# Two-layer hybrid backbone: the experts' steps reordered, the loads and the first modulation reworked, a ring of four row buffers

## The chip, the cores and the metric

The kernel runs on one core of a Trainium2 chip as one program. The metric is the device time of one execution in microseconds. The median of three runs before the change is 2327.03 us (2323.02 to 2341.6). The engines are PE (TensorE), DVE (VectorE), ACT (ScalarE), POOL (GpSimd) and SP (SyncE, which here only issues transfers and clears semaphores). They run on their own and meet only at semaphores.

## The reference

Two token groups, 128 context tokens and 256 latent ones (384 in all, width 1024), go through two layers. Each layer modulates and normalises its input, projects it once for three mixers (attention, a gated MLP, an RWKV scan), merges their outputs, and then does a mixture of experts:

```python
mod = jnp.dot(jax.nn.silu(cvec), P['mod_w'][l]) + P['mod_b'][l]
sh1, sc1, gt1, sh2, sc2, gt2 = jnp.split(mod[:, None, :], 6, axis=-1)
h = rms_norm(x, P['norm1_g'][l]) * (1 + sc1) + sh1
z = jnp.dot(h, P['w_in'][l])
...
x = x + gt1 * jnp.dot(merged, P['w_out'][l])
h2 = rms_norm(x, P['norm2_g'][l]) * (1 + sc2) + sh2
x = x + gt2 * moe(h2, P, l)
```

```python
_, idx = lax.top_k(scores + P['router_bias'][l].astype(jnp.float32), TOP_K)
...
hid = jax.nn.silu(jnp.einsum('nd,edf->nef', hf, P['exp_gate'][l])) * jnp.einsum('nd,edf->nef', hf, P['exp_up'][l])
routed = jnp.einsum('nef,efd->nd', hid * combine[..., None], P['exp_down'][l])
```

There are 64 experts of width 128, six per token, and a shared one of width 256. All is in float32; large products are split into a rounded high part and a low part and done in three passes.

## The kernel before

The order of the work is written out by hand, one list of instructions per engine, in a loop over the two layers. Weights come in tiles of 128 x 3072 floats (1536 KB).

**Beginning of the program.** SP issues the constants, X, six tiles of modulation weights (L472), the layer's vectors, rows and matrices (L481 to L484) and the first two weight chunks of the layer (L476), in that order on one queue. The six modulation tiles report in two lots of three. PE multiplies each tile (L1460) and turns the result around (L1468); ACT copies in between (L632); DVE takes the sum (L923). Only inside the layer loop do DVE add the bias and make the amplitude (L944 to L948), take three reciprocals of the norms' roots (L963), and ACT and DVE split the first weight chunk into W_hi (L455) and W_lo (L461). The first weight product (L1489) needs all of these. The second chunk is split behind the eight groups of the normalised input, which DVE scales (L954), ACT shifts and rounds (L643, L644) and DVE splits (L959). In the rows, ps is PSUM; arena, slot, h_room, branches and mat are areas of SBUF that several stages share, con the constants and vec a layer's vectors.

**Experts.** The router's choices are sorted into tiles of 64 rows, one expert each; 50 pairs of tiles are worked one after the other. Pair c holds expert c and, for 14 of the pairs, expert c + 50; in the other 36 the second half is an extra tile, for an expert that more than 64 tokens chose, and its weights are fetched on demand by ACT (L880), not at all where there is no such expert. `SEQ` is the order of the pairs; the 14 stand at places 0, 4, 8, 11, 15, 18, 22, 25, 29, 33, 36, 40, 43 and 47. The listed experts' weights go through a ring of six tiles that SP refills (L507) once the pair that used a place has done its down product. The first two places hold the shared expert until it is done.

Per pair, POOL gathers the tokens' rows (L578) into a ring of three; PE turns them around (L2108); ACT and DVE each copy half of the result (L870, L1388); PE does gate and up (L2121, both halves side by side in 128 x 64 tiles); ACT does the Silu (L898), DVE the product (L1401); PE turns the hidden rows (L2131), DVE copies them (L1410); PE does the down product (L2144, again 128 x 64); ACT and DVE each copy half of it (L876, L1394) into a ring of two, after waiting for the scatter that used the place before; POOL scatters it (L596).

```python
for i in range(PAIRS):
    gate_and_up(i)
    if i + 1 < PAIRS:
        turn_tokens(i + 1)
    if i:
        down(i - 1)
    turn_hidden(i)
```

**End of a layer.** SP reads the scattered rows back (L522) and issues the next layer's vectors, rows, matrices and first two chunks; DVE adds them up (L1420, L1422) and into X (L1427); PE turns the sums (L2162); ACT squares X (L617) and PE sums the squares (L1449); ACT takes the roots (L621). Then each engine waits for SP, which clears 42 semaphores, and branches back. The last layer does the same, and the output's transfer starts when X is complete.

## Time and profile before

The profiled execution took 2314.25 us, of which 2312.4 us are the span that the profile shows; the median of the three runs is 2327.03 us.

| engine | busy us | share of the span |
|---|---|---|
| PE matmul | 2053.9 | 89% |
| PE weight load | 1594.0 | 69% |
| DVE | 1125.8 | 49% |
| ACT | 745.1 | 32% |
| POOL | 332.8 | 14% |

| chain of waits, by line | share of the span |
|---|---|
| PE products of the mixers (L1489) | 41% |
| scatter of the experts' rows (y_rows) | 12% |
| PE gate and up (L2121) | 9% |
| PE down (L2144) | 5% |
| on-demand and modulation weights (h_room) | 2% |

The busy time of an engine is an average over stages with different limits, so the sections are better read one by one: the start, layer 0's mixers, its experts, the turn to layer 1, and the same again. The chain of waits follows back from the last instruction to whatever released each one.

### The profile page before, as it was taken

What the parts mean: (1) busy time and instruction counts of PE and PEld (TensorE: products, weight loads), DVE (VectorE), ACT (ScalarE), POOL (GpSimd) and SP (SyncE); (2) the same over time, 40 slices, a digit from 0 to 9 for tenths busy, and PEclk for the clock granted to TensorE, in tenths of its full rate; (3) what the DMA queues carried; (4) which work ended last, traced back from release to release, by engine and by line L of the source; (5) the groups of instructions that cost most, each with busy time, mean ns of one, the idle gap of its engine ahead of it and who ended that gap; (6) DMA issues with size and microseconds to landing.
All of it is one profiled execution on the core that took longest, in us unless ns stands there. A gap on an engine that the chain in (4) does not pass through costs nothing.

```text
span 2312.4 us, 51216 instructions
## 1 busy us (share of the span) xinstructions
PE 2053.9 (89%) x21418; PEld 1594.0 (69%) x21418; DVE 1125.8 (49%) x1795; ACT 745.1 (32%) x1264; POOL 332.8 (14%) x375
## 2 busy tenths in 40 slices
PE   4998888879998889999779988897899898999995
PEld 3996577759997555555479955786799774555554
DVE  2465577746545322222373765776553562222224
ACT  3333455533333112222143344563423231122121
POOL 0000032200000222222100001222000022232220
PEclk8999799989998999999889998999999989999998
DMA  8326410003334699999652364000133518989977
GB/s 322 120 110 223 185 62 9 3 28 132 115 137 164 227 371 345 347 347 349 239 213 91 126 255 165 4 8 3 70 131 128 211 56 324 355 334 348 347 284 290
DMA packets 69275, 438.06 MB, mean 189 GB/s; under 512 B 23856, under 2 KB 26800, under 8 KB 37424
## 3 DMA queue, kind: packets, MB, share of 16 engines
q1 hardware_dynamic: 37504, 381.94, 42.9%
q0 software_dynamic: 28800, 37.83, 5.0%
q10 hardware_dynamic: 2736, 14.94, 1.6%
q8 instruction: 173, 2.83, 0.5%
q14 instruction: 62, 0.51, 0.1%
HBM read 546.03 MB, written 57.93 MB: 261 GB/s over the span
## 4 chain that ended last, share of the span: by engine, by line
PE 63%; DMA 17%; DVE 11%; ACT 4%; issue 3%; SPq 0%; POOL 0%; ACTq 0%; DVEq 0%; POOLq 0%
PE ps L1489 41%; DMA y_rows<-arena,mat 12%; PE ps L2121 9%; PE ps L2144 5%; DMA h_room<-weights 2%; PE ps L2108 2%; PE ps L2040 2%; DMA slot<-weights 2%; DVE arena L1165 2%; DMA arena<-y_rows 1%; PE ps L2059 1%; DVE W_lo L461 1%; DVE arena L1151 1%; DVE arena L1033 1%; PE ps L2131 1%
## 5 line engine op out<-in xcount | busy, mean ns | idle before, releaser
L1489 PE MATMUL ps<-arena 64*64 64x64 f32 (+7 forms) x8896 | 338.5, 243 | 55.4 <-issue 17.4
L1489 PEld LDWEIGHTS ps<-arena 64*64 64x64 f32 (+3 forms) x8896 | 297.5, 142 | 98.3 <-issue 57.8
L2121 PE MATMUL ps<-arena 128*64 128x256 f32 x1408 | 271.1, 388 | 22.2 <-DMA h_room<-weights 18.5
L1489 PE MATMUL ps<-H_hi,W_lo 128*128 128x384 f32 x768 | 262.4, 342 | 25.0 <-DVE H_lo L959 22.8
L1489 PE MATMUL ps<-H_lo,W_hi 128*128 128x384 f32 x768 | 261.0, 340 | 0.0
L1489 PE MATMUL ps<-H_hi,W_hi 128*128 128x384 f32 x768 | 260.9, 340 | 0.0
L461 DVE TENSOR_TENSOR W_lo<-slot,W_hi 128x3072 fp32r<-128x3072 f32 x52 | 174.6, 3358 | 125.4 <-ACT W_hi L455 124.9
L2121 PEld LDWEIGHTS ps<-arena 128*64 128x64 f32 x1408 | 156.7, 139 | 101.6 <-issue 25.2
L455 ACT ACTIVATE W_hi<-slot 128x3072 fp32r<-128x3072 f32 x52 | 144.3, 2775 | 247.2 <-PE ps L1489 193.2
L562 POOL TENSOR_TENSOR arena<-arena,con 128x256 f32<-128x256 f32 x144 | 106.7, 741 | 712.3 <-ACT arena L766 561.4
L1394 DVE COPY arena<-ps 128x512 f32<-128x512 f32 x100 | 69.2, 692 | 261.0 <-DMA y_rows<-arena,mat 201.9
L2121 PE MATMUL ps<-h_room,arena 128*64 128x256 f32 x768 | 181.5, 391 | 0.0
L1489 PEld LDWEIGHTS ps<-H_hi,W_lo 128*128 128x128 f32 x768 | 145.5, 189 | 28.4 <-DVE W_lo L461 27.3
L1401 DVE SCALAR_TENSOR_TENSOR mat<-mat,ps 128x128 f32<-128x128 f32 x100 | 34.7, 347 | 240.5 <-ACT mat L898 240.4
L2144 PE MATMUL ps<-arena,mat 128*64 128x512 f32 x352 | 140.3, 609 | 11.8 <-DVE mat L1410 11.8
L876 ACT ACTIVATE arena<-ps 128x512 f32<-128x512 f32 x100 | 59.7, 597 | 276.9 <-DMA y_rows<-arena,mat 212.6
L596 POOL DMA_INDIRECT y_rows<-arena,mat x100 | 100.5, 1005 | 324.9 <-DVE arena L1394 283.5
L1489 PEld LDWEIGHTS ps<-H_lo,W_hi 128*128 128x128 f32 x768 | 145.4, 189 | 0.1
L1489 PEld LDWEIGHTS ps<-H_hi,W_hi 128*128 128x128 f32 x768 | 145.3, 189 | 0.0
L578 POOL DMA_INDIRECT arena<-h_rows,mat x100 | 101.7, 1017 | 211.4 <-PE ps L2108 187.8
L2121 PE MATMUL ps<-slot,arena 128*64 128x256 f32 x640 | 124.9, 383 | 0.0
L2108 PEld LDWEIGHTS ps<-con,arena 128*128 128x128 f32 x800 | 85.9, 141 | 38.7 <-issue 38.7
(290 smaller groups left out, 3691.1 us busy)
## 6 DMA issues: line engine op xcount, KB each, us to landing
slot<-weights SPq DMA_DIRECT2D x130, 1536.0 KB, 7.6
arena<-weights SPq DMA_DIRECT2D x92, 1536.0 KB, 10.2
h_room<-weights ACTq DMA_DIRECT2D x48, 1536.0 KB
branches<-weights ACTq DMA_DIRECT2D x24, 1536.0 KB
arena<-y_rows SPq DMA_DIRECT2D x8, 1536.0 KB, 18.8
slot<-y_rows SPq DMA_DIRECT2D x4, 1536.0 KB, 8.1
mat<-params SPq DMA_DIRECT2D x3, 1664.0 KB, 12.3
h_room<-weights SPq DMA_DIRECT2D x2, 1536.0 KB, 27.2
```

What stands on the lines that cost most here:

```text
L455: do(eng.activation(W_hi[m % 2][:, :], w, ACT.Copy), hi_ready)
L461: do(eng.tensor_tensor(W_lo[m % 2][:, :], slot[n % SLOTS][:, :], W_hi[m % 2][:, :].bitcast(F32), ALU.subtract), slot_taken[n % SLOTS], n / ...
L562: do(eng.tensor_tensor(BL[:, g, :].rearrange("p (u t) -> p u t", u=4), GB[:, 4 * g:4 * g + 4, :], con[:, None, m:m + HALF_P].to_broadcast( ...
L578: eng.indirect_dma_start(ROWS_IN[i % X_RING], None, h2_dram, bass.IndirectOffsetOnAxis(from_row[:, c:c + 1], 0), bounds_check=T - 1, oob_i ...
L596: eng.indirect_dma_start(y_dram, bass.IndirectOffsetOnAxis(to_row[:, c:c + 1], 0), YO[:, i % 2, :], None, bounds_check=T * TOP_K - 1, oob_ ...
L876: eng.activation(YO[:, i % 2, 0:512], ps[:, 6, :], ACT.Copy).then_inc(yo_act, 1)
L1165: do(eng.tensor_tensor(XG4, XG4, step, ALU.subtract), inv_ready)
L1394: eng.tensor_copy(YO[:, i % 2, 512:1024], ps[:, 7, :]).then_inc(yo_dve, 1)
L1489: mm = eng.matmul(*args, **kw)
L2108: mm = eng.transpose(ps[:, k // 4, (k % 4) * P:(k % 4 + 1) * P], ROWS_IN[i % X_RING][:, k * P:(k + 1) * P], ident)
L2121: mm = eng.matmul(ps[o, 2 + i % 2, 0:256], XT[:, i % 2, k, o], w[h][0][:, k * 256:(k + 1) * 256], start=(k == 0), stop=(k == KD - 1))
L2144: mm = eng.matmul(ps[o, 6 + q, :], hidT[:, i % 2, o], w[h][0][:, 2 * D + q * 512:2 * D + (q + 1) * 512], start=True, stop=True)
```

## The change

It does three things.

In the experts' loop, PE does down of the pair before directly behind gate and up, then turns the hidden rows, and turns tokens two pairs ahead instead of one; ACT and DVE follow. The gathered rows have a ring of four, the down products a ring of three. The 14 pairs with two listed experts stand at places 0, 1, 6, 10, 14, 18, 22, 26, 30, 34, 38, 42, 46 and 49.

At the beginning, SP loads only the first 146 of 2678 columns of the constants ahead of X; the first weight chunk goes ahead of the last two modulation tiles; the second chunk comes right behind the vectors, ahead of the rest of the constants, the rows and the matrices. Each modulation tile has its own semaphore. ACT's and DVE's split of the first chunk, two of the three reciprocals and the modulation with its amplitude stand ahead of the layer loop, and for the next layer at the end of the layer, ahead of the branch.

Engine order of PE in the expert loop, before (L2121 gate and up, L2108 turning tokens, L2144 down, L2131 turning hidden rows):

```order
L2121 MATMUL ps<-arena 64x256 x16
L2108 MATMUL ps<-con,arena 128x128 x8
L2144 MATMUL ps<-slot,mat 64x512
L2144 MATMUL ps<-h_room,mat 64x512
L2144 MATMUL ps<-slot,mat 64x512
L2144 MATMUL ps<-h_room,mat 64x512
L2131 MATMUL ps<-con,mat 128x128
L2121 MATMUL ps<-arena 64x256
```

The same on PE in the change, the first two pairs of the loop and the start of the third (L2158 gate and up, L2145 turning tokens, L2181 down, L2168 turning hidden rows):

```order
L2158 MATMUL ps<-arena 64x256 x16
L2145 MATMUL ps<-con,arena 128x128 x8
L2168 MATMUL ps<-con,mat 128x128
L2138 ISA
L2145 MATMUL ps<-con,arena 128x128 x8
L2158 MATMUL ps<-arena 64x256 x16
L2181 MATMUL ps<-arena,mat 64x512 x4
L2168 MATMUL ps<-con,mat 128x128
L2145 MATMUL ps<-con,arena 128x128 x8
L2158 MATMUL ps<-slot,arena 64x256
```

Turning tokens moved from between gate and up and down to a place behind turning hidden rows; the first pair turns two pairs' tokens.

SP's transfers at the beginning, before:

```order
L467 DMA con<-consts 128x2678
L468 DMA X<-xT 128x8x384
L472 DMA arena<-weights 128x3072 x4
L472 DMA h_room<-weights 128x3072 x2
L481 DMA vec<-params 128x142
L483 DMA row<-rows 128x576
L484 DMA mat<-params 128x3328
L476 DMA slot<-weights 128x3072 x2
```

And in the change:

```order
L472 DMA con<-consts 128x146
L473 DMA X<-xT 128x8x384
L484 DMA arena<-weights 128x3072 x4
L477 DMA slot<-weights 128x3072
L484 DMA h_room<-weights 128x3072 x2
L488 DMA vec<-params 128x142
L477 DMA slot<-weights 128x3072
L501 DMA con<-consts 128x2532
L496 DMA row<-rows 128x576
L497 DMA mat<-params 128x3328
```

Most of the constants moved behind the second weight chunk, and the first chunk moved ahead of the last two modulation tiles.

DVE's order at the end of a layer, before (L1420 and L1422 add the experts' rows, L1427 adds them to X):

```order
L1427 SCALAR_TENSOR_TENSOR X<-ps,mod,X 128x128 x8
L1420 TENSOR_TENSOR arena<-arena 128x1024 x3
L1422 TENSOR_TENSOR arena<-arena 128x1024
L1427 SCALAR_TENSOR_TENSOR X<-ps,mod,X 128x128 x16
L434 REGISTER_ALU
```

And in the change (L1460 adds to X, L946 takes the reciprocal, L466 makes W_lo):

```order
L1460 SCALAR_TENSOR_TENSOR X<-ps,mod,X 128x128 x8
L955 TENSOR_TENSOR mod<-next_mod,vec 128x36
L949 TENSOR_SCALAR amp<-mod 128x16
L950 TENSOR_TENSOR amp<-amp,vec 128x16
L946 RECIPROCAL arena<-arena 128x128
L1460 SCALAR_TENSOR_TENSOR X<-ps,mod,X 128x128 x8
L466 TENSOR_TENSOR W_lo_54<-slot,W_hi_52 128x3072
L946 RECIPROCAL arena<-arena 128x128
L439 REGISTER_ALU
```

Six instructions of the next layer stand ahead of the branch now, four of them ahead of the last addition to X.

The diff, cut:

```diff
-    if _i * _both // PAIRS != (_i - 1) * _both // PAIRS or _i == 0:
+    if _i < 2 or (_i >= 4 and (_i - 2) * (_both - 2) // (PAIRS - 2) != (_i - 3) * (_both - 2) // (PAIRS - 2)) or _i == PAIRS - 1:
-W_RING, X_RING = 6, 3
+W_RING, X_RING = 6, 4
...
-        ROWS_IN = [at(o, D) for o in (12112, 1920, 2944)]
+        ROWS_IN = [at(o, D) for o in (12112, D, 2 * D, 3 * D)]
-        YO = at(6992, 2, D)
+        YO = [at(o, D) for o in (6992, 6992 + D, 0)]
+        Y_RING = len(YO)
...
             for i in range(MOD_A):
                 n = DEPTH * N_CHUNKS + 1 + i
-                eng.dma_start(first_mod[i], weights[n:n + 1, :, :].rearrange("l p n -> (l p) n"))\
-                    .then_inc(first_landed if i < MOD_A // 2 else y_written, 16)
+                if i == 4:
+                    fill(0, 0, 0)
+                eng.dma_start(first_mod[i], weights[n:n + 1, :, :].rearrange("l p n -> (l p) n")).then_inc(ring_landed[i], 16)
...
+            begin(0, 0)
+            eng.dma_start(con[:, CON_FIRST:N_CON], consts[:, CON_FIRST:N_CON]).then_inc(once_moved, 16)
+            rest(0, 0)
+            eng.wait_ge(first_filled, MOD_A + 1)
...
# ACT
+                if c == 3:
+                    round_hi(eng, do, 0)
...
-                    if i >= 2:
-                        eng.wait_ge(y_sent[i % 2], layer * (8 * PAIRS) + 16 * (i // 2))
-                    eng.activation(YO[:, i % 2, 0:512], ps[:, 6, :], ACT.Copy).then_inc(yo_act, 1)
+                    if i >= Y_RING:
+                        eng.wait_ge(y_sent[i % Y_RING], sent_of(layer, i))
+                    eng.activation(YO[i % Y_RING][:, 0:512], ps[:, 6, :], ACT.Copy).then_inc(yo_act, 1)
...
                 root(do, 0)
+                eng.wait_ge(back_filled, 2)
+                round_hi(eng, do, 0)
                 squares(do, 2, True)
...
# DVE, ahead of the loop
+            do = InOrder(eng, norm_ready)
             eng.wait_ge(const_landed, 32)
+            for t in range(NT - 1):
+                reciprocal_of_root(do, t, norm_ready)
+            take_lo(eng, do, 0)
             eng.wait_ge(first_filled, MOD_A + 1)
             eng.tensor_copy(next_mod[:, :, :], ...).then_inc(first_filled, 1)
             eng.wait_ge(first_filled, MOD_A + 2)
+            first_modulation(do, norm_ready)
...
# DVE, a pair of the loop
-                    if i + 1 < PAIRS:
-                        turned(i + 1)
-                    if i:
-                        out_half(i - 1)
+                    if i == 0:
+                        turned(1)
                     eng.wait_ge(ht_filled, i + 1)
                     if i >= 2:
                         eng.wait_ge(dn_filled, i - 1)
                     eng.tensor_copy(hidT[:, i % 2, :], ps[:, 4 + i % 2, 0:P]).then_inc(ht_ready, 1)
+                    if i:
+                        out_half(i - 1)
+                    if i + 2 < PAIRS:
+                        turned(i + 2)
...
# DVE, end of a layer
                 residual_rows(1)
+                first_modulation(do, norm_ready)
+                reciprocal_of_root(do, 0, norm_ready)
                 residual_rows(2)
+                take_lo(eng, do, 0)
+                for t in range(1, NT - 1):
+                    reciprocal_of_root(do, t, norm_ready)
                 depart(eng, layer)
...
# PE
             for c in range(MOD_A):
-                if c == MOD_A // 2:
-                    eng.wait_ge(y_written, 16 * (MOD_A // 2))
+                eng.wait_ge(ring_landed[c], 16)
...
                 for i in range(PAIRS):
                     gate_and_up(i)
-                    if i + 1 < PAIRS:
-                        turn_tokens(i + 1)
                     if i:
                         down(i - 1)
+                    else:
+                        turn_tokens(1)
                     turn_hidden(i)
+                    if i + 2 < PAIRS:
+                        turn_tokens(i + 2)
```

## Rows read from the trace of the kernel before

**Rows 1.** Busy per stage: window, length, engines (instructions), PEclk, DMA share, GB/s.
```profile
773.00:1133.40 360.40, 341.54 (x2442) 187.29 (x2442) 94.43 (x199) 71.74 (x149) 98.23 (x97) 0.98 0.87 335
```

**Rows 2.** Chain of waits, first 70 us: start, us, what it waited on.
```profile
5.54 28.83 DMA h_room<-weights
...
40.38 1.43 PE ps L1460 x16
...
50.11 3.37 DVE W_lo L461
...
69.03 1.13 PE ps L1489 x5
```

**Rows 3.** PE's timeline, a pair: start, us, line, shapes [idle before <-releaser].
```profile
893.46 3.67 PE L2121 MATMUL ps<-arena 128*64 128x256 f32 x32
897.06 1.09 PE L2108 MATMUL ps<-con,arena 128*128 128x128 f32 x8
898.08 0.64 PE L2144 MATMUL ps<-arena,mat 128*64 128x512 f32 x1
...
899.95 0.33 PE L2131 MATMUL ps<-con,mat 128*128 128x128 f32 x1
900.21 0.43 PE L2121 MATMUL ps<-arena 128*64 128x256 f32 x1
```

**Rows 4.** PE's timeline, first two gate and up of layer 0.
```profile
773.01 3.67 PE L2121 MATMUL ps<-arena 128*64 128x256 f32 x32 [0.93 <-ACT arena L870]
...
786.41 0.66 PE L2121 MATMUL ps<-arena 128*64 128x256 f32 x1 [8.60 <-DMA h_room<-weights]
```

**Rows 5.** PE's timeline, first two and last gate and up of layer 1.
```profile
1906.13 3.67 PE L2121 MATMUL ps<-arena 128*64 128x256 f32 x32 [0.93 <-ACT arena L870]
...
1919.98 0.66 PE L2121 MATMUL ps<-arena 128*64 128x256 f32 x1 [9.04 <-DMA h_room<-weights]
...
2255.53 0.43 PE L2121 MATMUL ps<-arena 128*64 128x256 f32 x1
```

**Rows 6.** PE's timeline, the last pair of layer 0.
```profile
1124.93 0.43 PE L2121 MATMUL ps<-arena 128*64 128x256 f32 x1
...
1128.44 0.59 PE L2144 MATMUL ps<-arena,mat 128*64 128x512 f32 x1
...
1130.26 0.33 PE L2131 MATMUL ps<-con,mat 128*128 128x128 f32 x1
```

**Rows 7.** What waited for the scattered rows (us, times), and the scatters' landing.
```profile
  ACT arena L876: 212.6, 53
...
DMA to landing us min/median/max: 2.5/11.1/23.5
```

**Rows 8.** DMA queues in layer 0's expert loop: packets, MB, share of 16 engines.
```profile
q0 software_dynamic: 14256, 18.77, 15.4%
q10 hardware_dynamic: 720, 7.86, 5.1%
```

**Rows 9.** Busy per stage, columns as above, two stretches of layer 0's expert loop.
```profile
810.00:840.00 30.00, 26.20 (x185) 15.65 (x181) 5.15 (x12) 3.82 (x9) 6.09 (x6) 0.94 1.01 420
893.00:1043.00 150.00, 150.00 (x1091) 82.01 (x1091) 43.32 (x90) 32.97 (x67) 45.55 (x45) 1.00 0.91 343
```

**Rows 10.** DVE's timeline at the beginning.
```profile
43.36 0.20 DVE L923 COPY next_mod<-ps 128x36 f32<-128x36 f32 x1 [43.36 <-PE ps L1468]
```

**Rows 11.** DVE's timeline at the turn from layer 0 to layer 1.
```profile
1170.47 3.05 DVE L1427 SCALAR_TENSOR_TENSOR X<-ps,mod,X 128x128 f32<-128x128 f32 x8 [1.33 <-PE ps L2162]
1176.84 0.20 DVE L948 TENSOR_TENSOR mod<-next_mod,vec 128x36 f32<-128x36 f32 x1 [3.32 <-issue]
...
1177.49 2.93 DVE L963 RECIPROCAL arena<-arena 128x128 f32<-128x128 f32 x3
```

**Rows 12.** PE's timeline around a wait for extra weights.
```profile
825.78 0.40 PE L2121 MATMUL ps<-arena 128*64 128x256 f32 x1 [1.83 <-DMA branches<-weights]
...
831.07 1.09 PE L2108 MATMUL ps<-con,arena 128*128 128x128 f32 x8
```

More of the change, by code:

```diff
@@ L102 @@
 ROW, N_ROW = offsets([("sgu_b", 512), ("router_b", N_EXP)])
[L103 to L104 removed]
+CON, N_CON = offsets([("ones", P), ("cvec", KD * 2), ("sel", 2), ("heads", P), ("rot", P), ("cos", LAT), ("sin", LAT), ("ident", P), ("spread", P),
+                      ("causal", 4 * P), ("level", 12 * HALF_P), ("eye", HALF_P), ("iota", P), ("tok", 2 * NT * TOP_K)])
+CON_FIRST = CON["heads"]
 PAD = 388
@@ L318, in program @@
         csil_ready = sem("csil_ready")
-        first_landed, first_filled = sem("first_landed"), sem("first_filled")
-        y_written = sem("y_written")
+        first_filled = sem("first_filled")
+        once_moved = sem("once_moved")
         xg_landed = [sem(f"xg{i}_landed") for i in range(X_RING)]
-        y_sent = [sem(f"y{i}_sent") for i in range(2)]
+        y_sent = [sem(f"y{i}_sent") for i in range(Y_RING)]
         arrived = sem("arrived")
@@ L392, in program, with sent_of @@
         half = [slice(0, HD), slice(HD, P)]
+        def sent_of(layer, i):
+            return layer * (16 * len(range(i % Y_RING, PAIRS, Y_RING))) + 16 * (i // Y_RING)
         def first_half(n):
@@ L454, in round_hi @@
                 eng.wait_ge(parts_used, m - 1)
-            do(eng.activation(W_hi[m % 2][:, :], w, ACT.Copy), hi_ready)
+            do(eng.activation(W_hi[m % 2][:, :], w, ACT.Copy), hi_ready, m + 1)
         def take_lo(eng, do, m):
@@ L477, in fill, with rest @@
                               .rearrange("l p n -> (l p) n")).then_inc(slot_filled[s], 16)
+            for i in range(MOD_A):
+                n = DEPTH * N_CHUNKS + 1 + i
+                if i == 4:
+                    fill(0, 0, 0)
+                eng.dma_start(first_mod[i], weights[n:n + 1, :, :].rearrange("l p n -> (l p) n")).then_inc(ring_landed[i], 16)
             def begin(layer, extra):
                 eng.dma_start(vec[:, :], params[bass.ds(layer + extra, 1), :, N_MAT:N_MAT + N_VEC]
-                              .rearrange("l p n -> (l p) n")).then_inc(par_landed, 16)
+                              .rearrange("l p n -> (l p) n")).then_inc(vec_landed, 16)
+                if extra:
+                    fill(layer, 0, N_CHUNKS)
+                fill(layer, 1, extra * N_CHUNKS + 1)
+            def rest(layer, extra):
                 eng.dma_start(row[:, :], rows[bass.ds(layer + extra, 1), :].to_broadcast([P, N_ROW])).then_inc(par_landed, 16)
@@ L485, in begin @@
                               .rearrange("l p n -> (l p) n")).then_inc(par_landed, 16)
-                for s in range(SLOTS):
-                    fill(layer, s, extra * N_CHUNKS + s)
             begin(0, 0)
+            eng.dma_start(con[:, CON_FIRST:N_CON], consts[:, CON_FIRST:N_CON]).then_inc(once_moved, 16)
+            rest(0, 0)
+            eng.wait_ge(first_filled, MOD_A + 1)
+            for s in ring_landed:
+                eng.sem_clear(s)
             with eng.Fori(0, depth) as layer:
@@ L517, in _ @@
                 eng.wait_ge(dn_filled, PAIRS)
-                for i in range(2):
-                    eng.wait_ge(y_sent[i], layer * (8 * PAIRS) + 8 * PAIRS)
+                for i in range(PAIRS, PAIRS + Y_RING):
+                    eng.wait_ge(y_sent[i % Y_RING], sent_of(layer, i))
                 y_rows = y_dram.rearrange("(t p x) d -> t p (x d)", t=NT, p=P)
@@ L525, in _ @@
                 begin(layer, 1)
+                rest(layer, 1)
                 eng.wait_ge(arrived, 4 * layer + 4)
@@ L959, in lo_of @@
                     do(eng.tensor_tensor(H_lo[:, k, :], H[:, k, :], H_hi[:, k, :].bitcast(F32), ALU.subtract), ready)
-                for t in range(NT):
-                    eng.wait_ge(root_ready, t + 1)
-                    do(eng.reciprocal(RS1[:, tokens_of(t)], RS1[:, tokens_of(t)]))
+                reciprocal_of_root(do, NT - 1, None)
                 for k in range(KD + 2):
```

83 lines of the change are left out of this document (43 added, 40 removed).

## The prediction

> **What bounds the kernel now.** I read the busy time by stage first. The two expert loops take some 360 us of a span of 2312.4, and in them PE is busy for 341.54 of 360.40 us at a granted clock of 0.98, while the DMA engines are at 0.87 [rows 1]. So PE sets the pace there, with the transfers close behind. Next the chain of waits at the program's start: it is one transfer until 34.4, then PE, DVE and ACT in turns, until the second weight chunk's product starts at 69.03 [rows 2]. Then PE's timeline in the loop. There the reader should see a fixed period: gate and up at 893.46, turning the next tokens at 897.06, down at 898.08, turning the hidden rows at 899.95, and the next gate and up at 900.21, which is 6.75 us per pair with no gap [rows 3]. And at each loop's start a hole: the first gate and up stands at 773.01, the second at 786.41 after 8.60 us of waiting for an expert's weights that are fetched on demand [rows 4]; layer 1 has the same [rows 5].
>
> **The pair of the loop.** The change puts down behind gate and up, and turning tokens behind turning hidden rows. The first two work in 128x64 tiles, the other two in 128x128. Now the tile shape changes four times per pair, then twice. The last pair, which has no tokens left to turn, already runs the new sequence: gate and up to down takes 1128.44 - 1124.93 = 3.51, down to hidden 1130.26 - 1128.44 = 1.82 [rows 6]. In the usual pair gate and up to tokens is 3.60, tokens to down 1.02, down to hidden 1.87, hidden to gate and up 0.26 [rows 3]. In the new one hidden to tokens has no row. I bound it by the eighth part of eight turns that take 1.02, 0.13, and by today's 0.26, and take 0.13, since it too is one turn followed by another of its shape. Tokens to gate and up I price like tokens to down, 1.02. Sum 3.51 + 1.82 + 0.13 + 1.02 = 6.48, so 0.27 less per pair (0.14 by the other end).
>
> What covers the rest of the pair: ACT and DVE get their work about a pair earlier, because tokens are turned two pairs ahead. The Silu and the product that the hidden rows need now have down's 1.8 us as cover, where they had tokens and down; the last pair shows that this is enough, as nothing is idle before its hidden rows [rows 6]. POOL's two issues per pair stay; its gathers run one place further ahead.
>
> **The write-back.** ACT and DVE empty the down product into a ring of two places and wait there for the scatter: ACT alone 212.6 us in 53 waits, with a median of 11.1 us from issue to landing and 23.5 at most [rows 7]. With two places a scatter has two pairs, 13.5 us, less some 1.5 for the copy and the issue; with three it has 3 x 6.48 = 19.4 less the same. So nearly all landings fit, and those at the top do not.
>
> **The start of each loop.** The new order puts two pairs whose four tiles are all loaded ahead in the first two places, so the pair that needs the first extra tile is the third. I leave that tile's landing where it is: the third pair then starts where the second starts now, 13.40 us after the first in layer 0 and 13.85 in layer 1 [rows 4, 5]. After it come 47 pairs.
>
> Layer 0 now: 1124.93 - 773.01 = 351.9, which is 13.4 + 48 x 6.75 + 14.4 of stalls [rows 4, 6]. Layer 1: 2255.53 - 1906.13 = 349.4, with 11.5 of stalls [rows 5]. What of the stalls stays? Layer 0 fetches five extra tiles (7.86 MB, of 1536 KB each) [rows 8]; layer 1 stalls less. The fourth of layer 0 becomes tighter: it takes the place of the first, whose pair comes one later, while its own pair stays the sixth. And up to the 16th pair some 17 listed tiles, 5 extra ones and 15 pairs' rows (18.77 MB / 50 each) are wanted, 40.2 MB; at the 420 GB/s of the dense stretch that is 96 us [rows 8, 9], about what PE takes for them. So I take 8 us in layer 0 and 3 in layer 1, between none and today's 14.4 and 11.5.
> - Layer 0: 13.4 + 47 x 6.48 + 8 = 326.0, so 25.9 less.
> - Layer 1: 13.85 + 304.6 + 3 = 321.4, so 28.0 less.
>
> **The program's beginning.** Today the last three modulation chunks wait for one common landing at 34.4; then PE and ACT work through them until DVE's copy at 43.36 [rows 2, 10]. With a semaphore each, only the last chunk's work stands behind its landing: from 40.38 to 43.36, 3.0 us, or 4.4 if PE runs at the lower of its clocks, as I expect between loads 4 us apart. The queue ahead of that chunk loses most of the constants and gains one weight tile, some 0.3 MB more net, 0.7 us. Copy at 35.1 + 4.4 = 39.5 instead of 43.36: 3.9 less. Two of the three reciprocals (2.93 / 3 = 0.98 each) and the subtraction that makes W_lo (3.37) move ahead of it, under the loads [rows 2, 11]: 5.3 less. Together 9.2 until the second chunk's product at 69.03, since DVE's and ACT's sequence up to it is otherwise the same. The bounds: 5.3 if the copy moves not at all, 10.6 at the full clock. The rest of the constants, the rows and the matrices are loaded later; DVE asks for them behind the second chunk's split, and 3.3 MB at the rate of the start, 28.8 us for some 12 MB, are there about 9 us behind the second chunk.
>
> **The turn between the layers.** The three small operations (0.65), the reciprocals and the W_lo subtraction move in front of the loop's turn, but on the same engine, DVE. Only the idle 1.33 ahead of its last residual [rows 11] is filled, and the reciprocal there has to wait 0.5 for ACT's root. So 0.65 + 0.98 of work leave the stretch behind the turn, and 0.65 + 0.5 + 0.98 - 1.33 = 0.8 appear as a later last residual: 0.8 less, if the turn keeps its 3.32 us behind DVE's last instruction [rows 11]. If the turn comes from something that ends earlier, it would be up to 4 less; if ACT's added rounding delays its roots, nothing. At the program's end there is no next layer, and the same 0.83 delays the output's transfer: 0.8 more.
>
> **The sum.** -25.9 - 28.0 - 9.2 - 0.8 + 0.8 = -63.1. The profiled execution took 2314.25, which gives 2251. It lies 0.55% under the median of the runs, 2327.03, and I carry the difference over: 2264.
>
> **Rivals.**
> 1. **The transfers set the pace, not PE.** A steady pair moves 343 GB/s x 6.75 us = 2.32 MB [rows 9]. If that rate is the most this mix of rows and tiles gives, the pair stays at 6.75 whatever PE does, and only the holes shrink: 13.4 + 317.3 + 8 = 338.7 and 13.85 + 317.3 + 3 = 334.1, so 13.2 and 15.3 less; with the start 37.7, which is 2289. For it: the DMA engines show 0.91 in that stretch. Against it: 420 GB/s over 30 us in the same loop. The Trainium skill, DMA: Bandwidth & Descriptors, section Where 436 GB/s comes from, puts the limit of transfers between HBM and SBUF at about 358 GB/s per core. By that rule the 40.2 MB of the dense start would need 112 us, some 7 us more than I allow, and the time would be about 2271, an estimate. The trace does not agree, with 420 GB/s [rows 9]. Chance 0.13.
> 2. **The hole slides along.** The pair that needs the first extra tile comes later, but two more listed tiles are wanted before it, so all loads come later by a pair and stalls stay at today's 14.4 and 11.5; the pair saves only 0.14. Then 13.4 + 6.6 + 47 x 6.61 + 14.4 = 345.1 and 13.85 + 6.6 + 310.7 + 11.5 = 342.7, so 6.8 and 6.7 less; with the start and its lower bound 5.3 it is 19 less, 2308. Against it: one loop's hole ends with a landing, not with a queue behind it. Chance 0.04.
> 3. **Slower: PE waits a little in every pair and its clock falls.** After 1.83 us of waiting gate and up at 825.78 took 5.29 until the next tokens instead of 3.60 [rows 12], and the granted clock of that stretch is 0.94 where it is 1.00 later on [rows 9]: part of the block ran at the lower of the two levels, 1.2 and not 2.4 GHz. A pair that waits that long loses 3.5 us. If the tighter ring did this to 18 of the 100 pairs, the whole gain were gone; at 30 of them it is 42 slower, 2369. For it: the transfers have less slack than before. Against it: in the stretch of 22 pairs from 893 to 1043 none waits [rows 9]. Chance 0.03.
>
> **How the numbers follow.** Forecast 2264 with 0.80. Its own range: with no stalls, a turn 4 less and a start 10.6 less it is 63 + 11 + 3 + 1.4 = 79 less, 2248; with the pair at 6.61 and today's stalls 63 - 12 - 15 - 4 = 32 less, 2295, though both at once are not likely. I take 2242 to 2290, which holds rival 1 and the spread of the runs. One per cent, about what a measurement of this kernel can tell from no change, is 23 us. Faster by more than that: forecast and rival 1, 0.93. Within it: rival 2, 0.04. Slower: rival 3, 0.03.
>
> **What would show it.** PE's starts in a steady pair: 6.48 apart, with tokens directly ahead of gate and up; 6.75 would make the tile shapes worthless. First to third gate and up of each loop: 13 to 14 us. ACT's waits for the scatter: a small part of 212.6. DVE's first copy near 39.5 and the second chunk's product near 60. DVE's first operation of layer 1 still some 3.3 us behind its last. It is wrong if the DMA engines stand at 1.0 throughout the loop with PE waiting for weights, or if the granted clock in the loop falls under 0.95.

## The result, and the profile after

The change takes 2310.16 us (median of 14 runs, 2294.98 to 2319.63) where the kernel before takes 2328.36 (14 runs, 2320.45 to 2341.6). The ratio is 0.9911, with a 95% interval of 0.9892 to 0.9929: 21 us less by the ratio, 18 by the two medians. I had forecast 63 less, and the range of 2242 to 2290 does not hold the result. The profiled execution after took 2305.87 us, of which 2304.1 are its span, 8.3 less than the span before. The two profiles, stretch by stretch:

| stretch | before | after | change | forecast |
|---|---|---|---|---|
| start to the second chunk's product | 69.03 | 62.50 | -6.5 | -9.2 |
| from there to layer 0's first gate and up | 703.98 | 712.82 | +8.8 | 0 |
| layer 0's loop, first to last gate and up | 351.92 | 347.56 | -4.4 | -25.9 |
| from there to layer 1's second W_lo split | 73.74 | 77.89 | +4.2 | -0.8 |
| from there to layer 1's first gate and up | 707.46 | 707.83 | +0.4 | 0 |
| layer 1's loop | 349.40 | 339.13 | -10.3 | -28.0 |
| last gate and up to the end | 56.87 | 56.37 | -0.5 | +0.8 |

One pair of profiles is a rough measure of the loops. In a second profile of each kernel they take 344.1 and 341.7 us after, and 356.1 and 353.7 before; on the means of the two profiles the loops gain 8.2 and 11.1 us.

The steady pair, PE's timeline after, answers [rows 3]:

```profile
984.62 0.33 PE L2168 MATMUL ps<-con,mat 128*128 128x128 f32 x1
984.79 1.04 PE L2145 MATMUL ps<-con,arena 128*128 128x128 f32 x8
985.76 0.43 PE L2158 MATMUL ps<-arena 128*64 128x256 f32 x1
...
989.26 0.59 PE L2181 MATMUL ps<-arena,mat 128*64 128x512 f32 x1
...
991.08 0.33 PE L2168 MATMUL ps<-con,mat 128*128 128x128 f32 x1
```

Hidden to tokens 0.17, tokens to gate and up 0.97, gate and up to down 3.50, down to hidden 1.82: 6.46 in all, as the four terms of the forecast said (0.13, 1.02, 3.51, 1.82). But not every pair is steady. The same timeline 60 us earlier:

```profile
919.16 0.61 PE L2181 MATMUL ps<-slot,mat 128*64 128x512 f32 x1 [0.46 <-DVE arena L1425]
...
923.65 1.56 PE L2145 MATMUL ps<-con,arena 128*128 128x128 f32 x8 [2.30 <-DMA arena<-h_rows,mat]
925.14 0.69 PE L2158 MATMUL ps<-arena 128*64 128x256 f32 x1
```

Down waits for DVE, which waits for a scatter; then turning tokens waits for a gather; then gate and up runs its first products at 0.69 us, where the steady pair shows 0.43. Counted over layer 0's loop (what PE waited for: total, times, longest), and the gathers of the whole program from issue to landing:

```profile
PE ps L2145 <- DMA arena<-h_rows,mat: 13.1, 8, 2.3
PE ps L2158 <- DMA h_room<-weights: 5.3, 1, 5.3
PE ps L2181 <- DVE arena L1425: 4.4, 6, 1.6
```

```profile
DMA to landing us min/median/max: 3.6/19.3/35.2
```

Before, no wait for a gather appears in PE's loop, and gathers landed in a median of 11.6 us. But rows held the old loop too: after the second pair most of what PE waited for there was DVE's copy of the hidden rows, which stood behind a copy that waited for a scatter. In layer 0 of the kernel before:

```profile
PE ps L2144 <- DVE mat L1410: 6.6, 5, 2.0
```

In its layer 1 it is 6.7 us in 6 waits, and no other wait of PE is left there behind the second pair. The scatters' landing went from 11.1 [rows 7] to 16.0. The waits that [rows 7] shows (212.6 in 53) are still 182.5 in 41. The 32 pairs from the 17th to the 49th of layer 0, the later pairs from here on, take 6.93 us on average, before 6.81. The busy time by stage, columns as in [rows 1], for layer 0's loop and for a steady stretch of it:

```profile
775.32:1135.00 359.68, 331.37 (x2442) 189.87 (x2442) 95.52 (x199) 73.41 (x151) 100.61 (x98) 0.98 0.88 335
985.00:1050.00 65.00, 65.00 (x496) 37.92 (x495) 19.48 (x41) 14.56 (x30) 20.25 (x20) 1.00 0.95 358
```

The DMA engines are not full by their mean share, 0.88 and 0.95, and yet the rows come late. That is the question of the experiments.

### The profile page after: what moved, and what is told of

It is laid out like the page before. It is cut to its first block, busy times and chain, and to the rows that moved or that the text cites. A ratio compares the mean times of both kernels' runs of the same rounds, so it can differ in the third digit from the quotient of the medians.

```text
span 2304.1 us, 51223 instructions
## 1 busy us (share of the span) xinstructions
PE 2042.7 (89%) x21418; PEld 1605.7 (70%) x21418; DVE 1130.7 (49%) x1801; ACT 748.0 (32%) x1265; POOL 320.9 (14%) x377
## 4 chain that ended last, share of the span: by engine, by line
PE 54%; DMA 19%; DVE 13%; ACT 4%; issue 4%; PEld 3%; POOL 1%; SPq 0%; PEldq 0%; DVEq 0%; POOLq 0%; ACTq 0%
PE ps L1525 38%; DMA arena<-h_rows,mat 9%; PE ps L2158 8%; DMA y_rows<-arena,mat 6%; PE ps L2181 4%; PEld ps L1525 3%; PE ps L2145 2%; DMA slot<-weights 2%; DVE arena L1196 2%; DMA arena<-y_rows 1%; DMA h_room<-weights 1%; DVE W_lo L466 1%; DVE arena L1182 1%; DVE X L1460 1%; ACT arena L664 1%
## 5 line engine op out<-in xcount | busy, mean ns | idle before, releaser
L1525 PE MATMUL ps<-arena 64*64 64x64 f32 (+7 forms) x8896 | 337.1, 242 | 56.2 <-issue 18.4
L2158 PE MATMUL ps<-arena 128*64 128x256 f32 x1408 | 260.0, 385 | 7.2 <-DMA h_room<-weights 5.3
L466 DVE TENSOR_TENSOR W_lo<-slot,W_hi 128x3072 fp32r<-128x3072 f32 x53 | 178.0, 3359 | 139.5 <-ACT W_hi L460 139.1
L2158 PEld LDWEIGHTS ps<-arena 128*64 128x64 f32 x1408 | 150.9, 138 | 86.8 <-issue 18.4
L580 POOL TENSOR_TENSOR arena<-arena,con 128x256 f32<-128x256 f32 x144 | 92.9, 645 | 734.0 <-ACT arena L786 571.4
L2158 PE MATMUL ps<-h_room,arena 128*64 128x256 f32 x768 | 182.5, 392 | 0.0
L896 ACT ACTIVATE arena<-ps 128x512 f32<-128x512 f32 x100 | 59.8, 598 | 272.4 <-DMA y_rows<-arena,mat 182.5
L2181 PE MATMUL ps<-arena,mat 128*64 128x512 f32 x352 | 132.1, 594 | 8.9 <-DVE arena L1425 8.9
L2158 PE MATMUL ps<-slot,arena 128*64 128x256 f32 x640 | 135.4, 388 | 0.0
L2145 PE MATMUL ps<-con,arena 128*128 128x128 f32 x800 | 105.9, 275 | 30.0 <-DMA arena<-h_rows,mat 28.3
L1425 DVE COPY arena<-ps 128x512 f32<-128x512 f32 x100 | 68.6, 686 | 111.2 <-DMA y_rows<-arena,mat 106.9
L2145 PEld LDWEIGHTS ps<-con,arena 128*128 128x128 f32 x800 | 89.9, 141 | 36.4 <-DMA arena<-h_rows,mat 32.6
```

The lines of the kernel that those rows point to most:

```text
L466: do(eng.tensor_tensor(W_lo[m % 2][:, :], slot[n % SLOTS][:, :], W_hi[m % 2][:, :].bitcast(F32), ALU.subtract), slot_taken[n % SLOTS], n / ...
L580: do(eng.tensor_tensor(BL[:, g, :].rearrange("p (u t) -> p u t", u=4), GB[:, 4 * g:4 * g + 4, :], con[:, None, m:m + HALF_P].to_broadcast( ...
L896: eng.activation(YO[i % Y_RING][:, 0:512], ps[:, 6, :], ACT.Copy).then_inc(yo_act, 1)
L1425: eng.tensor_copy(YO[i % Y_RING][:, 512:1024], ps[:, 7, :]).then_inc(yo_dve, 1)
L1525: mm = eng.matmul(*args, **kw)
L2145: mm = eng.transpose(ps[:, k // 4, (k % 4) * P:(k % 4 + 1) * P], ROWS_IN[i % X_RING][:, k * P:(k + 1) * P], ident)
```

## The experiments

Theory **pace**: transfers, in some resource that the mean share doesn't show, need about as long per pair as PE. Rival **lead**: the rows are only issued too late for their longer landing. Ratios are against the kernel before.

### Which part gave the gain: the loop or the beginning

One kernel puts the old loop on the new beginning, the other the new loop on the old beginning.

```diff
 # old_loop (after, with the loop of before: order, pairs' places, rings)
-W_RING, X_RING = 6, 4
+W_RING, X_RING = 6, 3
 # old_start (before, with the loop of after): the reverse
```

> The kernel after, with the experts' loop of before (order of the steps, order of the pairs, rings of three and two); the beginning and the layers' turn stay new. If the first 170 us and the turn are worth what they show in the two traces (6.8 us gained at 170 us, lost again by 511 us; the turn 4 us longer), it is 2 to 6 us slower than before (ratio 1.001 to 1.003) and the loops take 352 and 349 us as before. If the beginning keeps the 9.2 us that I predicted, it is 9 us faster (0.996).

> The kernel before, with the experts' loop of after (order of the steps, order of the pairs, rings of four and three); beginning and turn stay old. If the whole gain comes from the loops and the turn costs 4 us, it is faster than the kernel after: 20 to 26 us under before (0.989 to 0.991). If the new beginning helps the loop too, it is 10 us under before (0.996).

The old loop on the new beginning takes 2324.48 us (0.997, 0.9941 to 0.9999), with loops of 352.1 and 350.5 us. The new loop on the old beginning takes 2310.8 (0.9918, 0.9891 to 0.9944), with loops of 347.1 and 343.4. So the beginning with its turn is worth about 7 us (by the interval 0 to 14) and the loop about 19 (13 to 25). By the one pair of profiles the beginning should have been worth less than nothing; the last experiment tells why it isn't.

### Lead or pace

```diff
 # five_rows
-W_RING, X_RING = 6, 4
+W_RING, X_RING = 6, 5
-ROWS_IN = [at(o, D) for o in (12112, D, 2 * D, 3 * D)]
+ROWS_IN = [at(o, D) for o in (12112, D, 2 * D, 3 * D)] + [branches[:, SLOT_W:SLOT_W + D]]
 # half_gate
-for k in range(KD):
+for k in range(0, KD, 2):
```

> The kernel after with a ring of five gathered row buffers (the fifth in an area that is free in the loop), so each gather may start one pair, 6.5 us, earlier. Theory 'lead': the gathers land 15 to 25 us after their issue only because they queue up behind weight tiles, and one more pair of lead covers it; PE's waits ahead of turning tokens vanish, 20 to 35 us less than after (ratio 0.976 to 0.982 against before). Theory 'pace': rows and weights together fill the transfers' share of a pair, so the backlog just grows by one more transfer; PE's loop stays at 340 to 350 us and the time within 5 us of after, with gathers landing 20 to 30 us after issue.

> The kernel after, with gate and up taking only every second of the eight blocks of the contraction: 8 instead of 16 products per pair, all transfers unchanged. PE's pair would be about 6.46 - 1.75 = 4.7 us, the loop of 49 pairs some 240 us if PE set the pace. Theory 'pace': the loops stay at 320 to 345 us, and what they then take is the floor of the transfers. Theory 'lead': the loops fall to 260 to 290 us.

With five buffers the time is 2302.74 us (0.9906, 0.9877 to 0.9935), no different from after. The loops take 344.8 and 341.5, the gathers land in a median of 19.2 us (theory pace expected 20 to 30), and PE's waits have mostly changed their place, from the gathers to the scatters; in layer 0's loop:

```profile
PE ps L2181 <- DVE arena L1425: 11.8, 5, 6.7
...
PE ps L2145 <- DMA arena<-h_rows,mat: 2.0, 2, 1.7
```

The kernel half_gate leaves out half the products of gate and up, so PE's free pair is 4.73 us, and yet the loops take 332.7 and 327.1 (2269.3 us in its one run): 15 and 12 us less than after, not 85. What PE waits for there, layer 0:

```profile
PE ps L2181 <- DVE arena L1425: 35.5, 19, 5.1
PE ps L2145 <- DMA arena<-h_rows,mat: 28.3, 17, 3.2
PE ps L2158 <- DMA h_room<-weights: 5.7, 1, 5.7
```

Nearly all of it is rows, in both directions (DVE's L1425 copies down's result and waits for a scatter); weights are waited for once. So a longer lead for the gathers is no cure, and the transfers need 6.5 to 6.7 us per pair (mean of the later pairs), however fast PE is. The scatters' ring was not lengthened, so for them lead is not excluded by this pair of runs. The 6.5 to 6.7 lie above PE's new 6.46 and just under the old 6.75, so the old order could show less of it.

### Which transfers, and where

The last but one scatter of layer 0 runs without company. The starts of its 4 KB packets, read from the trace's list of packets:

```
1131.84  8 rows     1132.00  8     1132.16  8     1132.31  8     1132.47  1     1132.62  1     1132.78  1
```

Thirty-five rows go out in waves of eight, 0.16 us apart, and then three alone. I read this as eight DMA engines that carry the 35 rows, one of them seven; the trace does not name the engine of a packet. The Trainium skill, DMA: Bandwidth & Descriptors, section The descriptor swizzle, says the same of a 128-partition transfer: partitions 0 to 63 on engines 0 to 7, and on each engine four neighbours and the four that lie 32 further on. The trace's seven fit it: rows 0 to 31 are four for each of engines 0 to 7, and rows 32 to 34 all belong to engine 0. An expert's tokens fill the first rows of a half tile, so with 36 tokens (the mean, 384 x 6 / 64) engine 0 has eight rows and the seven others four; in 36 of 50 pairs the other half is an extra tile, mostly empty. Weights, whose tiles fill all 128 rows, cost the mean engine 5.07 us per pair: 78.5% of a steady pair, by the DMA queues of that stretch (packets, MB, share of 16 engines):

```profile
q1 hardware_dynamic: 1802, 19.66, 78.5%
q0 software_dynamic: 2954, 3.54, 15.7%
```

The rows are 1.0 us of the mean engine (15.7%), but up to 2 x 8 x 0.16 = 2.56 of the fullest, an estimate for 36 tokens: 7.6 us, above PE's 6.46, while the mean stays under 1. Four kernels test it. The first swaps the halves in every second pair that has one listed expert, the second does so with half the gate and up products left out, the third shortens the packets of the weights, the fourth spreads an expert's tokens over the rows of its half.

```diff
 # swapped_halves, half_gate_swapped: nine small operations on SEL_P, and
-                    return out
+                    return out[::-1] if c >= N_EXP - PAIRS and c % 2 else out
 # short_packets
-eng.dma_start(ring[i % W_RING], weights[bass.ds(layer * N_CHUNKS + n, 1), :, :]
+for a in range(0, SLOT_W, D):
+    eng.dma_start(ring[i % W_RING][:, a:a + D], weights[bass.ds(layer * N_CHUNKS + n, 1), :, a:a + D]
 # spread_rows
+do(eng.tensor_copy(spare(0, P).rearrange("p (g e b) -> p g e b", g=4, b=4),
+                   c_("iota", P).rearrange("p (g b e) -> p g e b", g=4, b=4)))
-do(eng.tensor_tensor(ONE_P, c_("iota", P)[:, None, :].to_broadcast([P, n, P]),
+do(eng.tensor_tensor(ONE_P, spare(0, P)[:, None, :].to_broadcast([P, n, P]),
```

> The kernel after; in every second of the 36 pairs with one listed expert, that expert's rows stand in rows 64 to 127 of the tile and the extra tile's in rows 0 to 63. Nothing else moves; nine small operations are added to the routing (about 1 us per layer). Theory 'half the engines': the rows of a half tile are carried by half of the 16 DMA engines, which therefore have more to do than the mean share of 0.90 says; alternating evens it out, and the loops fall from 340 to 347 us to 320 to 330 (ratio 0.975 to 0.985 against before). Theory 'packets take turns': a row packet waits for a weight packet of 12 KB on each engine, wherever the rows lie; then the loops stay at 340 to 347 us and the time within 5 us of after.

> The kernel with half of the gate and up products, so that PE's pair is 4.73 us and the loops show the floor of the transfers (332.7 and 327.1 us there), with the halves swapped in every second single pair as in swapped_halves. Theory 'half the engines': the floor falls by a tenth or more, to 290 to 305 us. Theory 'packets take turns': the floor stays at 320 to 335 us.

> The kernel after, with each listed expert's tile of 128 x 3072 floats loaded by three transfers of 128 x 1024 in place of one, so that its packets are 4 KB and not 12 KB. Theory 'packets take turns': a row packet then waits for a third of the time, the gathers and scatters land in about 8 instead of 16 to 19 us (median), the waits ahead of turning tokens and of down vanish, and the loops fall to 320 to 330 us (ratio 0.975 to 0.985). Theory 'half the engines', or any theory by which the sum of the bytes sets the pace: landings and loops stay (340 to 347 us), or grow by a per cent or two through more packets.

> The kernel after, with the tokens of an expert spread otherwise over the 64 rows of its half tile: neighbours in the list go to rows 4 apart, so that each of the eight DMA engines of a half has 4 to 5 of 36 rows. As it stands, in the last scatter of the trace 35 rows go out in four waves of eight and then three more alone, 0.16 us apart: one engine has seven, the others four. Theory 'the fullest engine': that engine sets the pace (5.0 us of weights and 2 x 8 x 0.16 = 2.6 us of rows per pair, 7.6), the others have 6.3; spread, every engine of the half has 6.4, and the loops fall from 340 to 347 us to 322 to 335 (ratio 0.975 to 0.985), though each half stays where it was. Theory 'the half': eight engines stay fuller than the other eight, and the loops stay at 335 to 347 us; then swapping halves is what counts.

| kernel | time, us | ratio | loops, us | later pairs, us | gather, median |
|---|---|---|---|---|---|
| after | 2310.16 | 0.9911 | 347.6, 339.1 | 6.93, 6.88 | 19.3 |
| swapped_halves | 2283.92 | 0.9798 (0.9743 to 0.9852) | 333.6, 325.3 | 6.45, 6.46 | 9.9, 11.9 by layer |
| half_gate_swapped | 2231.81, one run | | 311.9, 300.0 | 5.94, 5.97 | 17.4, 15.3 |
| short_packets | 2296.56 | 0.9857 (0.981 to 0.9905) | 339.6, 337.6 | 6.61, 6.86 | 8.0 |
| spread_rows | 2266.84 | 0.9756 (0.9722 to 0.9789) | 331.1, 320.6 | 6.45, 6.46 | 12.2, 13.3 |

Swapping takes the floor of the loops from 332.7 and 327.1 to 311.9 and 300.0 us; in layer 0 that is a smaller fall than the 290 to 305 that I expected. With half the products left out in both, the window from 985 to 1050 us shows what the mean share had hidden, first without the swap and then with it:

```profile
985.00:1050.00 65.00, 50.33 (x313) 26.18 (x309) 17.41 (x36) 12.49 (x27) 18.27 (x18) 0.92 0.91 364
```

```profile
985.00:1050.00 65.00, 54.37 (x339) 27.75 (x339) 20.81 (x44) 14.87 (x33) 22.34 (x22) 0.95 1.00 399
```

In both PE waits for transfers; with uneven rows they stop at a mean share of 0.91 and 364 GB/s, with evened rows they reach 1.00 and 399. With whole products and the swap no later pair waits at all; layer 0's loop, 333.6 us, still misses the 320 to 330 of its theory, by what happens in the first pairs. Spreading alone, which leaves each half where it was, does the same. In its trace the scatter shown above has no tail: four waves of eight start at 1106.76 to 1107.23, and the last three packets start together at 1107.38 to 1107.41. So how a half's rows lie within it set the pace, and not that only one half is filled. That it is the engine which is full, and not something else that goes by the place of a row, rests on the waves and on the page. Of the 14 waits behind rows in layer 0's loop (8 for gathers, 6 of down) one is left in spread_rows, with rings as long as after, and it stands ahead of turning the third pair's tokens:

```profile
PE ps L2160 <- DMA h_room<-weights: 6.6, 1, 6.6
PE ps L2147 <- DMA arena<-h_rows,mat: 5.4, 1, 5.4
```

Short packets more than halve the landing of the gathered rows, from 19.3 to 8.0 us. The Trainium skill, same page, section Queues, rings and completion order, says that each engine takes turns between its queues packet by packet, and the shorter landing behind shorter packets fits that. But now the weights are late, and the loops gain only 8.0 and 1.5 us; layer 0:

```profile
PE ps L2159 <- DMA slot<-weights: 7.5, 2, 5.2
PE ps L2159 <- DMA h_room<-weights: 3.3, 1, 3.3
PE ps L2159 <- DMA arena<-weights: 3.3, 1, 3.3
```

Here packet length decided who waited on a full engine, rows or weights, and hardly how long the loops took. The theory of half the engines foresaw what the swap gives and missed the shorter landings; the theory of packets that take turns foresaw the landings and missed the loops.

### What the order of the steps is worth once rows are even

```diff
 # old_kernel_swapped: before, with the two edits of swapped_halves
```

> The kernel before, with the halves swapped in every second single pair as in swapped_halves, and nothing else. It tells what the evened load is worth by itself. If the order of the steps is worth 0.29 us per pair only once the transfers no longer set the pace, the old loops keep 6.75 us per pair, lose most of their 14 and 11 us of stalls, and take 338 to 345 us each: 10 to 22 us under before (ratio 0.991 to 0.996), against 0.980 with the new order. If the evened load alone is the gain and the order is worth nothing, it reaches 0.980 too.

The old kernel with evened rows takes 2316.92 us (0.9939, 0.9916 to 0.9963), with loops of 346.3 and 339.6 and later pairs of 6.75 without a wait. So uneven rows cost the old loops about 6 and 10 us. Against 0.9798 with the whole change the difference is 1.4%, or 33 us, by the two intervals 19 to 47. So with even rows the change is worth about half of the 63 us that I forecast, and with rows as they were a third.

### The turn between the layers

After, SP issues a refill of 1536 KB just before DVE ends the layer (SP's timeline), and DVE's first operation of layer 1 stands 6.41 us behind its last, where [rows 11] had 3.32:

```profile
1176.62 0.34 SPq L477 DMA_DIRECT2D slot<-weights  x1
```

```profile
1176.38 0.95 DVE L946 RECIPROCAL arena<-arena 128x128 f32<-128x128 f32 x1
1183.75 0.95 DVE L946 RECIPROCAL arena<-arena 128x128 f32<-128x128 f32 x1 [6.41 <-issue]
```

Before, that refill came at 1186.80, behind the new layer's first split, which ended at 1186.53. Now the split stands ahead of the turn, and frees the slot there.

```diff
 with eng.Fori(0, depth) as layer:
+    eng.wait_ge(h_scaled, 1)
     with eng.Fori(1, C_EXP // SLOTS) as i:
```

> The kernel after, with the first refill of a weight slot in each layer held back until DVE has scaled the first group of the new layer's input. Theory 'code load': at the turn between the layers DVE starts 6.4 us behind its last operation, instead of 3.3, because its next instructions are loaded while the refill of 1536 KB, issued 0.7 us before DVE's end, holds the DMA engines; held back, DVE starts 3 to 4 us behind its last operation, and from the last gate and up of layer 0 to the second chunk's split it takes 74.5 instead of 77.5 us. If something else holds DVE, 77 us stay.

```profile
1169.06 0.95 DVE L947 RECIPROCAL arena<-arena 128x128 f32<-128x128 f32 x1 [3.22 <-issue]
```

It is 3.22 us again, and 74.64 us from the last gate and up to the second split, where it was 77.89 (2294.6 us in its one run). The five profiles here with the refill held back all take 74.6 to 74.8 us for that stretch, the seven others with the new turn and whole products 77.0 to 78.0. The last 16 KB packet of the instruction queue ahead of that DVE operation starts at 1181.53 after, 2.2 us before it and during the refill; with the refill held back it starts at 1167.10, 2.0 us before it. That it waits behind the refill's packets is the likely link; shown is that the refill causes the delay.

### The start of the loops, and a better version

In swapped_halves first to third gate and up takes 23.0 and 22.6 us, of which 8.4 and 7.9 are a wait for the third pair's tokens; POOL clears a buffer (2.7 us) ahead of each of the first gathers.

```diff
 # swapped_early = swapped_halves + late_refill, and
-                        do(eng.memset(ROWS_IN[i], 0.0), blank)
 # all_three = swapped_halves + short_packets + late_refill; all_three_early without the memsets
 # spread_swapped_early = swapped_early + spread_rows
```

> The kernel after with swapped halves, the first refill of each layer held back as in late_refill, and without the three memsets of 2.7 us each that POOL does between the first gathers (what stands in those buffers is finite). The third gather is then issued 5 us earlier. If the 8.4 us that PE waits for the tokens of the third pair in swapped_halves come from that late issue, first to third gate and up falls from 23 to 15 to 17 us and the loops to 318 to 328 us, the time to 0.970 to 0.975 of before. If the wait is for the transfers behind it in any case, 23 us stay and only the turn's 3 us are gained.

> The kernel after with swapped halves, weight tiles loaded in three transfers with packets of 4 KB, and the first refill held back. If the two cures add up (even load, rows that needn't wait for long packets), the rows of the first pairs come in time and first to third gate and up is 13 to 16 us; loops 318 to 325 us, ratio 0.968 to 0.974. If short packets now only slow the weights down, PE waits ahead of gate and up for weights as in short_packets (15 us per loop), the loops stay at 325 to 335 us and the ratio at 0.978 or above.

> all_three without the memsets between the first gathers. If the late issue of the first gathers costs anything beside the packets, 2 to 6 us less than all_three; if not, the same.

> swapped_early with the tokens spread over the rows of their half as well. The steady pairs already run at PE's 6.46 us there; what is left is 14 us to the third gate and up and 12 us of waits in the first pairs of layer 0. If these hang on the fullest DMA engine too, layer 0's loop falls from 330 to 320 to 325 us and the ratio to 0.970 to 0.973; if on the sum of the bytes or the landing of the extra tiles, it stays at 0.975.

| kernel | time, us | ratio | loops, us | first to third, us |
|---|---|---|---|---|
| swapped_early | 2267.44 | 0.9747 (0.9712 to 0.9783) | 329.6, 318.1 | 14.1, 14.4 |
| all_three | 2274.02 | 0.976 (0.9727 to 0.9792) | 333.7, 319.6 | 19.1, 16.7 |
| all_three_early | 2264.88 | 0.9747 (0.9715 to 0.9778) | 329.4, 316.8 | 13.0, 13.0 |
| spread_swapped_early | 2269.44 | 0.9757 (0.9717 to 0.9797) | 329.8, 318.0 | 13.9, 14.0 |

The early gathers close the hole: all_three and all_three_early differ in them alone, and the stretch falls from 19.1 and 16.7 us to 13.0 in both layers. The cures of all_three do not add up as hoped (318 to 325 us per loop): in layer 0 PE now waits 4.1 us once for a listed expert's weights. swapped_early and all_three_early are about 1.6% faster than after, and spread_rows, a change of two lines, can't be told from them. What layer 0's loop takes more than layer 1's, some 12 us, is no fuller engine, as spreading changed nothing. In spread_swapped_early about half of it is waits for the extra tiles' weights (7.9 us against 2.1), of which layer 0 fetches five and layer 1 two; the other half no run separates.

### The beginning, profile by profile

after_again and before_again are the two kernels unchanged.

> The kernel after once more, for a second profile. At the eleventh split of a weight chunk (layer 0, behind attention and scan) the profiles with the new beginning so far stand between 501 and 512 us, mean 507, the one of after at 511.8; the three with the old beginning at 511, 517 and 519. If the 6.8 us of the beginning are lost by a wait that the change brings, this profile shows 511 to 513 us again. If the stage in between varies from run to run by PE's granted clock, it is as likely at 501 to 508.

> The kernel before once more, for a second profile. If its first profile was on the lucky side of the same spread, the eleventh split stands at 512 to 519 us instead of 511.4, and the loops take 350 to 352 and 348 to 351 us as before.

Their single runs took 2299.03 and 2325.26 us. The eleventh split stands at 505.26 in the second profile of after and at 509.77 in that of before, under my bound of 512; and the loops of before, which I had expected to stay within 2 us, took 356.1 and 353.7. Over all 18 profiles: the second split stands at 56.2 to 59.8 (14 with the new beginning, mean 57.7) and at 65.2 to 70.1 (4 with the old, mean 67.0), 9.3 us apart; the eleventh at 501.1 to 515.3 (mean 507.1) and at 509.8 to 518.6 (mean 514.3), 7.2 apart, with a spread of some 4 us in each group. Between the second and the eleventh lies work that no kernel here changes, and it takes 442 to 459 us. PE's granted clock differs there from run to run; after and five_rows, whose code is the same up to this point, in one stretch (clock third from the end):

```profile
200.00:240.00 40.00, 37.43 (x271) 24.43 (x263) 20.32 (x50) 14.18 (x36) 0.00 (x0) 0.78 0.64 235
```

```profile
200.00:240.00 40.00, 35.85 (x324) 25.51 (x321) 25.44 (x62) 16.86 (x43) 0.00 (x0) 1.00 0.78 288
```

So 7 of the +8.8 us of the table lie in this stretch, where profiles differ by up to 17: the profiled run of after took 452.7 us there, that of before 445.7. On the means the change keeps about 7 us of its 9. What sets the granted clock in that stretch stays open.

## Why the prediction was wrong, point by point

- **The pair: right.** 6.46 for 6.48.
- **The write-back: wrong.** I compared the landings of before with a ring of three, and said that nearly all fit. With the change the landings grew from 11.1 to 16.0 us, and ACT still waits 182.5 us. A landing time measured in one order and ring does not hold for another.
- **What of the stalls stays: wrong, and it decided.** I took 8 and 3 us. Measured by the forecast's own form: 347.56 - 15.48 - 47 x 6.46 = 28.5 in layer 0, and 339.13 - 15.68 - 303.6 = 19.8 in layer 1. Of these, waits behind rows are 15.3 and 15.9, and the sixth pair's extra tile is 5.3; the rest is products that run slower behind the waits, as far as the rows show. The step that failed is the check of the transfers against 420 GB/s [rows 9], on which the 8 and 3 us rest. It asked whether the bytes fit into 16 engines, and they do; it did not ask how they lie on them. Nor did I ask what today's stalls were: in layer 1 behind the second pair PE's waits all stood behind scatters. Rival 1 named the right bound, transfers before PE, and 6.75 as the pair (measured 6.9); it got 0.13, because I weighed it with the same mean rate. The result is 21 us beyond even its 2289, and its rate of 343 GB/s was no limit by itself: half_gate_swapped moves 399 GB/s in the stretch shown, and spread_rows carries the same bytes with no wait in the later pairs.
- **Rival 2 came nearest by luck.** Its 2308 lies 2 us from the result, but its terms were not seen: the pair is 6.46 and not 6.61, the third pair starts 15.5 us after the first and not 20, and the stalls did not stay at 14.4 and 11.5 but grew.
- **Rival 3's mechanism came true in small.** PE waited in 10 pairs of layer 0's loop and 12 of layer 1's, and products behind the longer waits run slower (0.69 us for 0.43 after a wait of 2.30); rows, not listed weights, were late. The granted clock of layer 0's loop stayed at 0.98.
- **The first to the third pair: near.** 15.5 and 15.7 for 13.4 and 13.85; a gather ends it, not an extra tile. The tighter fourth extra tile came as feared: 5.3 us of waiting.
- **The beginning: right in size.** The second split comes 9.3 us earlier on the mean of the profiles, for 9.2. DVE's copy stands at 38.1 to 41.7 in the 14 profiles with the new beginning (mean 39.6, for 39.5). This pair of profiles shows only -6.5, with copy and product at 41.00 and 62.50 for 39.5 and 60:

```profile
41.00 0.20 DVE L965 COPY next_mod<-ps 128x36 f32<-128x36 f32 x1 [7.13 <-PE ps L1506]
```

- **The turn: wrong in sign.** I kept the 3.32 us behind DVE and did not ask what the earlier split releases: a slot, and so a transfer at the moment of the turn. It is +4.2 in place of -0.8; of this the refill costs 3.3, and with the refill held back it is still +0.9. The end, -0.5 for +0.8, is small beside what the profiles' ends differ by (56.2 to 57.1 us with whole products).

In this pair of profiles the loops fall 39 us short of the forecast and the turn 5, which is about what the ratio lacks (63 - 21 = 42). Uneven rows explain only part of the 42, since evened rows help the old loops too: between two evened kernels the change is worth 33 us, not 63.

## What to carry to other kernels

A mean busy share of 16 DMA engines can hide one full one: where only some rows of a transfer carry data, work out what the fullest engine has, row by row, before you say that PE sets the pace. Spreading the valid rows cost two lines here and gave 36 us, where the whole change without it gave 21. When an operation moves ahead, follow also the buffer that it frees, and the transfer that then starts.

## What was not expected of the hardware

The rows of an indirect transfer go out by their place in the tile: 35 neighbouring rows left in four waves of eight and a tail of three single packets, 0.16 us each, and the same 35 rows spread over their half left without the tail. A refill of 1536 KB that starts just before an engine jumps back in its program delays its restart from 3.2 to 6.4 us. And the same stretch of unchanged work takes 442 to 459 us over the 18 profiles, with a granted clock of 0.78 and 1.00 in one 40 us window of it: a single pair of profiles cannot show a gain of 7 us ahead of it.
